# Index scores in groups of four between shares of the gate products

**Trace summary.** The page is one execution under the profiler, slowest core; times in us unless marked ns, Lnnn a source line. Parts: engine busy times, 40 slices in busy tenths (PEclk is TensorE's granted clock), DMA queues, the critical chain, the costliest instruction groups (busy, mean ns, idle before and its releaser), DMA issues.

```text
span 2623.4 us, 35446 instructions
## 1 busy us (share of the span) xinstructions
PE 2550.6 (97%) x12466; PEld 1976.9 (75%) x12472; DVE 1505.0 (57%) x2516; ACT 1135.4 (43%) x1960; POOL 1057.7 (40%) x440
## 2 busy tenths in 40 slices
PE   8999999999999999999999999998999999999998
PEld 6867667788888788676677888885887776887776
DVE  6148648743323641676577234226788755689765
ACT  3344444533322433544535223325347554347554
POOL 4432213354445344322244444442447512447612
PEclk9999999999999999999999999999999999999999
DMA  6321112233223243211132333231334211224211
GB/s 203 97 85 57 49 49 88 73 108 98 91 96 104 80 120 96 71 57 50 48 97 88 97 103 96 92 108 48 97 115 137 73 33 57 96 88 158 81 33 57
DMA packets 66891, 227.94 MB, mean 87 GB/s; under 512 B 8784, under 2 KB 8912, under 8 KB 66768
## 3 DMA queue, kind: packets, MB, share of 16 engines
q1 hardware_dynamic: 66192, 224.73, 26.8%
q10 hardware_dynamic: 576, 1.57, 0.2%
HBM read 216.57 MB, written 2.10 MB: 83 GB/s over the span
## 4 chain that ended last, share of the span: by engine, by line
PE 75%; DVE 10%; DVEq 8%; ACT 3%; issue 2%; POOL 0%; ACTq 0%; DMA 0%; SPq 0%
PE bank L402 21%; PE bank L404 20%; PE bank L403 20%; DVEq L2326 5%; PE bank L621 3%; PE bank L591 3%; PE bank L607 2%; PE bank L597 1%; PE bank L876 1%; DVEq L2348 1%; PE bank L850 1%; PE bank L1261 1%; PE bank L1233 1%; PE bank L1232 1%; PE bank L1231 1%
## 5 line engine op out<-in xcount | busy, mean ns | idle before, releaser
L498 POOL TENSOR_TENSOR w_lo<-w_raw,w_hi 128x1024 fp32r<-128x1024 f32 x404 | 1013.4, 2516 | 1550.7 <-ACT w_hi L411 1544.8
L402 PE MATMUL bank<-x_hi,w_hi 128*128 128x512 f32 x2048 | 827.4, 404 | 28.1 <-DVE x_lo L2556 10.7
L404 PE MATMUL bank<-x_hi,w_lo 128*128 128x512 f32 x2048 | 804.2, 393 | 0.0
L403 PE MATMUL bank<-x_lo,w_hi 128*128 128x512 f32 x2048 | 803.1, 392 | 0.0
L411 ACT ACTIVATE w_hi<-w_raw 128x1024 fp32r<-128x1024 f32 x400 | 419.5, 1055 | 434.6 <-PE bank L404 350.0
L402 PEld LDWEIGHTS bank<-x_hi,w_hi 128*128 128x128 f32 x2048 | 387.8, 189 | 126.8 <-issue 28.8
L404 PEld LDWEIGHTS bank<-x_hi,w_lo 128*128 128x128 f32 x2048 | 387.5, 189 | 83.7
L403 PEld LDWEIGHTS bank<-x_lo,w_hi 128*128 128x128 f32 x2048 | 388.2, 190 | 74.4 <-issue 1.0
L402 PE MATMUL bank<-rhs_hi,w_hi 128*128 128x512 f32 x624 | 245.3, 393 | 3.3 <-DVE rhs_lo L1686 3.3
L403 PE MATMUL bank<-rhs_lo,w_hi 128*128 128x512 f32 x624 | 243.7, 390 | 0.0
L404 PE MATMUL bank<-rhs_hi,w_lo 128*128 128x512 f32 x624 | 243.3, 390 | 0.0
(11 more groups left out here) (418 smaller groups left out, 3165.9 us busy)
## 6 DMA issues: line engine op xcount, KB each, us to landing
w_raw<-w SPq DMA_DIRECT2D x404, 512.0 KB, 3.4
work<-proj SPq DMA_DIRECT2D x60, 64.0 KB, 2.0
ln_in<-x SPq DMA_DIRECT2D x4, 512.0 KB, 7.4
out<-residual SPq DMA_DIRECT2D x8, 256.0 KB, 2.1
p_raw<-p ACTq DMA_DIRECT2D x2, 512.0 KB, 3.4
silu_z_nsa<-b_q SPq DMA_DIRECT2D x16, 64.0 KB, 2.4
work<-b_q SPq DMA_DIRECT2D x16, 64.0 KB, 2.4
silu_z_nsa<-b_kc SPq DMA_DIRECT2D x8, 64.0 KB, 2.0
```

What stands on the lines that cost most here:

```text
L402: nc.tensor.matmul(out, wh, xh, start=first, stop=False)
L403: nc.tensor.matmul(out, wh, xl, start=False, stop=False)
L404: S.last = nc.tensor.matmul(out, wl, xh, start=False, stop=last)
L498: S.nc.gpsimd.tensor_tensor(S.wl[s][:, :], S.raw[s][:, :], S.wh[s][:, :].bitcast(F32), ALU.subtract).then_inc(S.lo_ready[s], 1)
```

**Timings so far.**

| what | before |
|---|---|
| median of 3 runs | 2624.16 us (2623.35 to 2626.28) |
| the profiled execution | 2625.22 us, span 2623.4 us |
| TensorE busy | 2550.6 us, 97% of the span |
| VectorE, ScalarE, GpSimd busy | 57%, 43%, 40% |
| share of the chain of waits: TensorE, VectorE, ScalarE | 75%, 10%, 3% |
| score matmuls of the index (L1261) | 1% of the chain of waits |
| index stretch of the first layer | about 152.4 to 188.2 us |
| index stretch of the second layer | about 1049 to 1085 us |

**Reference program.**

```python
def dsa_attention(q, k, v, iq, ik, iw):          # by blocks of 128 queries
    idx_logits = jnp.einsum('bqhd,bkd->bqhk', iqb, ik).astype(jnp.float32)
    score = jnp.einsum('bqh,bqhk->bqk', iwb.astype(jnp.float32), jax.nn.relu(idx_logits))
    score = jnp.where(admiss[None], score, NEG)
    _, sel = lax.top_k(score, n_sel)
...
    gates = jax.nn.sigmoid(g.reshape(b, s, N_BRANCH, D_MODEL))     # g: columns of x @ w_in
    merged = (gates[:, :, 0] * (o_fox @ w_up_fox[i])
              + gates[:, :, 1] * (o_sb @ w_up_sb[i])
              + gates[:, :, 2] * (o_dsa @ w_up_dsa[i]))
```

**Modification.** Score matmuls come two, then four at a time (five times), then two; behind each group comes one share of the gate products. There are 7 shares (of 4 or 5 tiles) where there were 12 (of 2 or 3 tiles). ScalarE's taking of finished gate units is moved to match: it comes behind the first relu of each group of four or, at the end, of two.

```diff
@@ a_tensor
             m = nc.tensor.matmul(S.X[n % 4][:, 0:w], q[:, b * P:w], k[:, 0:w], start=True, stop=True)
             m.then_inc(S.idx_ready, 1)
-            if n % 2 == 1:
-                gate_share(S, pe, L, IDX_FILL, n // 2, 12)
+            if n % 4 == 1 or n == 23:
+                gate_share(S, pe, L, IDX_FILL, (n + 2) // 4, 7)
@@ a_scalar
             nc.scalar.activation(S.r[n % 2][:, 0:w], S.X[n % 4][:, 0:w], ACT.Relu).then_inc(S.relu_done, 1)
-            if n % 2 == 0 and n:
-                gate_takes(IDX_FILL, 12, n // 2 - 1)
-        gate_takes(IDX_FILL, 12, 11)
+            if n % 4 == 2:
+                gate_takes(IDX_FILL, 7, n // 4)
+        gate_takes(IDX_FILL, 7, 6)
```

**Effect.** About level: a run takes 0.35% more time than it did.

The changed kernel is slower. Its median is 2633.49 us (2632.44 to 2637.27, 7 runs) against 2624.16 us (2622.86 to 2626.28, 7 runs): a ratio of 1.0035, 95% interval 1.0025 to 1.0045, or 9.3 us.

The account below looks back on a forecast made before the run. TensorE, busy 97% of the span, was taken as the bound. Crossings alone would give 4.1 us over two layers; counted forward through the end, about 0.9 us remained, hence 2623.2 us, range 2619.4 to 2627.5 us.

Parts of the forecast that it names:

- The saved crossings: TensorE's switches between index scores and gate products: 0.41 us there and back, 5 of 12 fewer, saving 2.05 us a layer.
- The stall inside the groups: Index steps 10 to 13, four in flight: a GpSimd hold on VectorE stalls TensorE about 0.6 us a layer.
- The end: Index stretch's end: last accumulation meets GpSimd, about 2.4 us instead of 0.75; TensorE goes on only about 0.45 us earlier.
- The way to the slower side: Later GpSimd splits lengthen next attention's maxima and top-k chain 2 to 3 us a layer: about 2629 us; chance slower 0.08.

**Why the prediction was wrong.**

The main cause of the measured outcome is the order on ScalarE at the end of the index stretch. The change puts the copy of the third gate unit and the split behind it between the last two relus. The last relu comes later, its accumulation on VectorE runs beside GpSimd's half of the split, and the decay picks behind it run beside the next split. TensorE's wait for the picks grows from 0.95 to 4.31 us in each layer, and a lower clock behind it costs another 1.5 us. With that copy alone put behind the last relu, the changed kernel took 2623.11 us instead of 2633.49; with that copy alone put between the last two relus, the kernel before rose from 2624.47 us (its median beside these runs) to 2638.58.

- **The saved crossings: right.** I counted 0.41 us for each crossing between scores and gate products, five fewer a layer, 2.05 us. With every copy placed behind the last relu of its group, no group stalls, and TensorE gets from the first index score to the first `fox` score in 32.69 us. Before, it ran out of work 35.87 - 0.95 = 34.92 us after that first score. The difference of 2.2 us is the crossings.
- **The stall inside the groups: right in kind, too small.** A score waits for a relu four steps back, and I counted 0.6 us a layer for that, in index steps 10 to 13. These took 2.55 us (165.18 to 167.73) where 1.49 us are needed. Steps 18 to 21 stall as well: 2.90 us where 1.92 us are needed. Together they eat 2.0 us, about the whole gain: in the changed kernel TensorE ran out of work 39.16 - 4.31 = 34.85 us after its first index score, against 34.92 us before.
- **The end: this step failed.** I forecast that the last relu would come behind a copy and a split, and that the last accumulation would then meet GpSimd and take 2.4 us; it took 2.49. From there I went on with the picks at their old price, so that "TensorE goes on about 0.45 us earlier". I had not followed GpSimd to its next split. The fourth gate unit ends while the held accumulation runs, its split starts on GpSimd at 189.00 us, and the picks, which began at 188.86, take 2.64 us instead of 0.50. TensorE went on 3.29 us later, 3.74 us a layer away from the forecast. The picks make 2.14 us of that; the other 1.6 us were there when the last accumulation ended, most of them the stalls above (2.0 us where I had counted 0.6). I had also given 1.06 us for copy and split together, which is the split alone: from the start of the copy to the next relu are 1.43 us.
- **The clock: left out.** I took TensorE's wait as time lost one for one. Behind 4.31 us of idling its granted clock fell, and the same 17 matmuls took 4.35 instead of 2.75 us. With the picks made early, TensorE neither waited there nor lost its clock (1.00). Together with the 3.74 us above, the clock makes 5.3 us a layer, or 10.5 us for two; the time missed the forecast by 10.3 us.
- **The way to the slower side: wrong place.** I named later splits that fall on the maxima and top-k rounds of the next attention, and about 2629 us. The time is lost before the first of those: with the three picks made ahead of the accumulations, so that TensorE waits for the relus alone, the changed kernel took 2624.39 us.

**What to carry to other kernels.**

When work is regrouped on one engine, follow what the other engines put between the pieces, and on to the first instruction that the bottleneck engine waits for; a price for one collision is not enough when the next one is already on its way. A copy that nothing urgent needs belongs behind the short operations that gate the next stage, not between them: here that move alone was worth 10.4 us (2633.49 to 2623.11). With every copy placed so, the regrouping did pay: 2618.88 us, 5.6 us less than the kernel before. And an idle stretch of the matmul engine that grows to several microseconds is to be priced with the slower matmuls behind it.

**What the runs showed of the hardware.**

- TensorE's clock: behind a wait of 0.95 us the granted clock stayed at 1.00. Behind 4.31 us without a matmul the mean of the next 4.4 us was 0.61, and behind 5.47 us it was 0.50, which is 1.2 instead of 2.4 GHz, for the next 5.3 us. Gate products followed one another every 0.43 us there instead of every 0.23 us. The Trainium skill, "TensorE: Matmul & The Clock Gate", section "What's actually happening", names the same two levels, a lower one for an idle and a higher one for a busy TensorE. The traces agree.
- VectorE beside GpSimd: an accumulation of 512 columns takes 0.75 us alone and 2.49 us when GpSimd's split of 2.38 us started 0.44 us ahead of it. Picks that started 0.14 us ahead of a split took 2.64 us, and ended 0.08 us behind it. Picks that had run for 0.28 us when a split started took 0.50 us, as always, and the split took 2.47 instead of 2.38 us. Of three held picks only one was long (2.37 us), the others took about 0.22 us each. The Trainium skill, "SBUF — State Buffer", section "Who interferes with whom", says that a VectorE instruction with two inputs in SBUF contends with a GpSimd instruction that reads SBUF, and that with a copy or cast in a two-port mode whoever issues first shuts the other out for the whole instruction. The traces agree for the accumulation, and for the picks if each of the three is taken by itself; that the picks run in such a mode no run shows.
- Crossings: the change between scores (weights of 64 rows) and gate products (128 rows) cost about 0.2 us each way at a clock of 1.00: four score instructions of 256 columns take 0.63 us and eight take 1.06 us, and the first gate product behind them takes 0.43 us, the next 0.23 us. The Trainium skill, "TensorEngine Tiling (Array Packing)", section "Key Properties", says that a change of tiling mode drains TensorE. No run here kept the rows and changed the rest, so whether the rows are the reason stays open.
